# The first attention of a hybrid decoder layer: value products with tokens in the partitions

## What was changed

The value product of each 128x128 tile is turned round: the exps are the weights and 65 columns (64 values and a column of ones) move, so tokens lie in the partitions of the result and the sum is column 64 of each. VectorE takes the reciprocal of 128x4 sums and multiplies; TensorE then transposes four 128x128 tiles for each pair of heads, and VectorE copies them out. Score groups are up to 1024 columns wide (160 of them), with two PSUM buffers instead of four. Blocks go by pairs of heads. `dve_der2` comes in block 30 instead of after block 21.

```diff
-                groups, blocks = [], []
-                for h in range(8):
+                groups, blocks, last_group = [], [], []
+                for c in range(4):
                     for qb in range(4):
-                        b = len(blocks)
-                        blocks.append((h, qb))
-                        for j in range(4 * qb + 1):
-                            groups.append((h, b, [(j, 0, 512, 0)]))
-                        groups.append((h, b, [(4 * qb + 1, 0, 384, 128)]))
-                        groups.append((h, b, [(4 * qb + 2, 0, 256, 256), (4 * qb + 3, 256, 128, 384)]))
+                        for h in (2 * c, 2 * c + 1):
+                            b = len(blocks)
+                            blocks.append((h, qb))
+                            for j in range(0, 4 * qb, 2):
+                                groups.append((h, b, [(j, 0, 512, 0), (j + 1, 512, 512, 0)]))
+                            groups.append((h, b, [(4 * qb, 0, 512, 0), (4 * qb + 1, 512, 384, 128)]))
+                            groups.append((h, b, [(4 * qb + 2, 0, 256, 256), (4 * qb + 3, 256, 128, 384)]))
+                            last_group.append(len(groups) - 1)
...
+                NSB, NPT = 2, 3
+
                 def scores(g):
-                    return PS[g % 4]
+                    return PSALL[:, 1024 * (g % 2): 1024 * (g % 2 + 1)]
...
-                def v_ones(h, j):
-
-                    o = j * 768 + (h // 2) * 192 + (h % 2) * 64
-                    return VA[:, o:o + 128]
+                def v_one(h, j):
+                    return VA[:, j * 528 + h * 66: j * 528 + h * 66 + 65]
+
+                def transposes_after(g):
+
+                    for n in range(15):
+                        if g == last_group[2 * n + 1] + 2:
+                            return n
+                    return None
...
-                RD = [BCE[:, i * 512:(i + 1) * 512] for i in range(2)]
+                RD = sbt(ph, "RD", 8, F32)
+                OB = [VA[:, 8448 + i * 512: 8960 + i * 512] for i in range(2)]
+                TPS = PS[6].bitcast(BF16)
                 ROWS = BCE[:].bitcast(BF16)
-                PT = [PTA[:, i * 512:(i + 1) * 512] for i in range(5)]
+                PT = [PTA[:, i * 1024:(i + 1) * 1024] for i in range(3)]
...
-                    pool.memset(VAF[:, :, 32:64], BF16_ONE_PAIR).then_inc(s_ones, 1)
+                    pool.memset(AP(VA, NVA, 64, [[66, 128], [1, 1]]), 1.0).then_inc(s_ones, 1)
...
-                    for g in range(4):
+                    for g in range(NSB):
                         pe_scores(g)
                     for g in range(len(groups)):
-                        if g + 4 < len(groups):
-                            pe_scores(g + 4)
+                        if g + NSB < len(groups):
+                            pe_scores(g + NSB)
                         pe_pv(g)
                         if mod_due(g):
                             pe_mod(16 + g // 5, 7)
+                        n = transposes_after(g)
+                        if n is not None:
+                            pe_ot(n)
+                    pe_ot(15)
+
+                def pe_ot(n):
+                    pe.wait_ge(s_on, 2 * n + 2)
+                    if n:
+                        pe.wait_ge(s_ota, n)
+                    for u in range(4):
+                        i = pe.matmul(TPS[:, u * 128:(u + 1) * 128], OB[n % 2][:, u * 128:(u + 1) * 128], ident_b,
+                                      is_transpose=True)
+                    i.then_inc(s_ott, 1)
...
-                    if g >= 4:
-                        pe.wait_ge(s_exp, g - 3)
-                    if g == 72:
+                    if g >= NSB:
+                        pe.wait_ge(s_exp, g - NSB + 1)
+                    if g == last_group[7] + 1:
                         pe.wait_ge(s_aug[1], 192)
...
@@ -417,13 +441,15 @@
                 def pe_pv(g):
                     h, b, tiles = groups[g]
                     pe.wait_ge(s_exp, g + 1)
+                    q_tile = 4 * blocks[b][1]
                     for j, off, nq, q0 in tiles:
-                        if j == 0 and b >= 3:
-                            pe.wait_ge(s_on, b - 2)
-                        last = (q0 == 384)
-                        i = pe.matmul(PS[4 + b % 3][:, q0:q0 + nq], v_ones(h, j), PT[g % 5][:, off:off + nq],
-                                      start=(j == 0), stop=last, skip_group_check=True)
-                        if last:
+                        if j == 0 and b >= 2:
+                            pe.wait_ge(s_on, b - 1)
+                        for u in range(q0 // 128, (q0 + nq) // 128):
+                            o = off + u * 128 - q0
+                            i = pe.matmul(PS[4 + b % 2][:, u * 65:(u + 1) * 65], PT[g % NPT][:, o:o + 128], v_one(h, j),
+                                          start=(j == 0 and u == 0), stop=(j == q_tile + u), skip_group_check=True)
+                        if q0 == 384:
                             i.then_inc(s_o, 1)
...
-                            act.activation(AP(VA, NVA, tt * 768, [[192, 4], [128, 2], [1, 64]]),
-                                           AP(PSALL, 4096, (tt % 4) * 512, [[128, 4], [64, 2], [1, 64]]), AF.Copy).then_inc(s_va, 1)
+                            act.activation(AP(VA, NVA, tt * 528, [[66, 8], [1, 64]]),
+                                           AP(PSALL, 4096, (tt % 4) * 512, [[64, 8], [1, 64]]), AF.Copy).then_inc(s_va, 1)
                     for g in range(len(groups)):
                         act.wait_ge(s_s, g + 1)
-                        act.activation(PT[g % 5][:, 0:width(g)], scores(g)[:, 0:width(g)], AF.Exp).then_inc(s_exp, 1)
+                        act.activation(PT[g % NPT][:, 0:width(g)], scores(g)[:, 0:width(g)], AF.Exp).then_inc(s_exp, 1)
...
+
+                def dve_ot(n):
+                    c, qb = n // 4, n % 4
+                    dve.wait_ge(s_ott, n + 1)
+                    dve.tensor_copy(OT[:, c * 2048 + qb * 512: c * 2048 + (qb + 1) * 512], TPS[:, 0:512]).then_inc(s_ota, 1)
...
                     for b, (h, qb) in enumerate(blocks):
-                        c, p0, ob = h // 2, (h % 2) * 64, PS[4 + b % 3]
+                        n, ob, rd = b // 2, (4 + b % 2) * 512, (b % 2) * 4
                         dve.wait_ge(s_o, b + 1)
-                        if b == 0:
-                            dve.wait_ge(s_aug[0], 64)
-                            dve.wait_ge(s_aug[1], 192)
-                        dve.reciprocal(RD[b % 2][p0:p0 + 64, :], ob[64 - p0:128 - p0, :]).then_inc(s_rd, 1)
+                        dve.reciprocal(RD[:, rd:rd + 4], AP(PSALL, 4096, ob + 64, [[65, 4]])).then_inc(s_rd, 1)
                         dve.wait_ge(s_rd, b + 1)
-                        dve.tensor_tensor(OT[p0:p0 + 64, c * 2048 + qb * 512: c * 2048 + (qb + 1) * 512],
-                                          ob[p0:p0 + 64, :], RD[b % 2][p0:p0 + 64, :], ALU.mult).then_inc(s_on, 1)
-                        if b == 21:
+                        if h % 2 == 0 and n >= 2:
+                            dve.wait_ge(s_ott, n - 1)
+                        dve.tensor_tensor(AP(VA, NVA, 8448 + (n % 2) * 512 + (h % 2) * 64, [[128, 4], [1, 64]]),
+                                          AP(PSALL, 4096, ob, [[65, 4], [1, 64]]), AP(RD, 8, rd, [[1, 4], [0, 64]]),
+                                          ALU.mult).then_inc(s_on, 1)
+                        if h % 2 == 0 and n:
+                            dve_ot(n - 1)
+                        if b == len(blocks) - 2:
                             dve_der2()
+                    dve_ot(15)
...
```

More of the change, by code:

```diff
@@ L20 @@
 NVA = 16 * 768
-BF16_ONE_PAIR = 1.0 + 0x3F80 / 2.0 ** 23
 C_C = 0
@@ L208, in build_nc @@
                 s_on = sem("dve_o")
+                s_ott = sem("pe_o_transposed")
+                s_ota = sem("dve_ot")
                 G_CS, G_END = 20, 24
-                groups, blocks = [], []
-                for h in range(8):
+                groups, blocks, last_group = [], [], []
+                for c in range(4):
                     for qb in range(4):
-                        b = len(blocks)
-                        blocks.append((h, qb))
-                        for j in range(4 * qb + 1):
-                            groups.append((h, b, [(j, 0, 512, 0)]))
-                        groups.append((h, b, [(4 * qb + 1, 0, 384, 128)]))
-                        groups.append((h, b, [(4 * qb + 2, 0, 256, 256), (4 * qb + 3, 256, 128, 384)]))
+                        for h in (2 * c, 2 * c + 1):
[6 more added lines that the diff above has]
+                            last_group.append(len(groups) - 1)
                 def mod_due(g):
                     return g % 5 == 1 and g // 5 < 32
+                NSB, NPT = 2, 3
                 def scores(g):
-                    return PS[g % 4]
+                    return PSALL[:, 1024 * (g % 2): 1024 * (g % 2 + 1)]
                 def width(g):
                     return sum(t[2] for t in groups[g][2])
```

(12 more changed lines are left out.)

## What the kernel has to compute

```python
def fox_attention(q, k, v, log_f):
    F = jnp.cumsum(log_f.astype(jnp.float32), axis=-1)
    ...
    for i in range(S // Q_BLOCK):
        q0, q1 = i * Q_BLOCK, (i + 1) * Q_BLOCK
        s = jnp.einsum('bhqd,bhkd->bhqk', q[:, :, q0:q1], k[:, :, :q1]).astype(jnp.float32) * scale
        s = s + F[:, :, q0:q1, None] - F[:, :, None, :q1]
        ...
        p = jax.nn.softmax(s, axis=-1)
        outs.append(jnp.einsum('bhqk,bhkd->bhqd', p.astype(v.dtype), v[:, :, :q1]))
```

## Where the time went without the edit

| | before |
|---|---|
| time, median of 2 runs | 1056.09 us (1055.67 to 1056.52) |
| profiled execution: time, span of the slowest core | 1055.68 us, 1054.1 us |
| spans of the 8 cores | 1047.0 to 1054.1 us |
| busy share of the span: PE, DVE, ACT, POOL | 88%, 64%, 50%, 28% |
| attention stage, first score to the next stage's first matmul | 154.4 to 316.9 us |
| exps L488 | 288, 137.3 us busy |
| reciprocals L607 | 32, mean 3355 ns, 107.4 us busy |
| score matmuls L409, value matmuls L424 | 320 of each, 110.0 and 108.5 us busy |

### Its profile

The page is one execution under the profiler, slowest core; times in us unless marked ns, Lnnn a source line. Parts: engine busy times, 40 slices in busy tenths (PEclk is TensorE's granted clock), DMA queues, the critical chain, the costliest instruction groups (busy, mean ns, idle before and its releaser), DMA issues.

```text
span 1054.1 us, 15846 instructions; the slowest of 8 cores (1047.0 to 1054.1 us)
## 1 busy us (share of the span) xinstructions
PE 926.0 (88%) x5237; PEld 444.4 (42%) x5237; DVE 671.2 (64%) x740; ACT 527.2 (50%) x849; POOL 298.0 (28%) x283
## 2 busy tenths in 40 slices
PE   0669999999589976976797799999999999999997
PEld 0224445554234343444343344444444444444443
DVE  6445537999586676868588477777777777222222
ACT  1135448999484554556589444445445445111111
POOL 5010011210003472465155245554433343100000
PEclk9979999999798988989899799999999999999999
DMA  9975018893703500214578155445322220243331
GB/s 176 178 194 113 2 24 121 113 132 30 1 1 55 116 2 11 31 16 67 169 235 256 30 80 80 79 72 80 60 41 40 40 34 7 85 151 104 120 119 61
DMA packets 40269, 87.75 MB, mean 83 GB/s; under 512 B 7840, under 2 KB 8096, under 8 KB 39936
## 3 DMA queue, kind: packets, MB, share of 16 engines
q0 software_dynamic: 21456, 41.59, 26.2%
q1 hardware_dynamic: 18736, 45.15, 16.0%
HBM read 111.12 MB, written 16.79 MB: 121 GB/s over the span
## 4 chain that ended last, share of the span: by engine, by line
PE 72%; DVE 8%; DMA 8%; issue 4%; ACT 4%; POOL 2%; SPq 1%; another core or an unknown queue 1%; DVEq 0%; ACTq 0%; POOLq 0%
PE ps L1304 29%; PE ps L1380 14%; PE ps L797 6%; PE ps L409 5%; PE ps L424 5%; PE ps L331 3%; DMA sb_wa<-wada 3%; PE ps L809 2%; PE ps L339 2%; DMA sb_OT<-xT 2%; DVE sb_BCE L607 2%; DVE sb_Ym L1089 1%; PE ps L1207 1%; DMA sb_FW<-wtv 1%; DMA x1s<-sb_x1C 1%
## 5 line engine op out<-in xcount | busy, mean ns | idle before, releaser
L1304 PE MATMUL ps<-sb_BIGA,sb_AR 128*128 128x512 bf16 x1408 | 305.8, 380 | 0.0
L1337 DVE SCALAR_TENSOR_TENSOR sb_AR<-ps,sb_smalls,sb_AR 128x1024 f32<-128x1024 f32 (+2 forms) x176 | 225.7, 1283 | 87.8 <-ACT sb_AR L1313 77.6
L1304 PEld LDWEIGHTS ps<-sb_BIGA,sb_AR 128*128 128x128 bf16 x1408 | 138.3, 98 | 167.2 <-issue 2.2
L1313 ACT ACTIVATE sb_AR<-ps,sb_smalls 128x1024 f32<-128x1024 f32 x88 | 106.0, 1205 | 158.9 <-PE ps L1304 158.9
L1380 PE MATMUL ps<-sb_wd,sb_G 128*128 128x512 bf16 x704 | 152.1, 379 | 0.0
L488 ACT ACTIVATE sb_ptf<-ps 128x512 bf16<-128x512 f32 (+1 forms) x288 | 137.3, 732 | 19.8 <-remote 9.6
L607 DVE RECIPROCAL sb_BCE<-ps 64x512 f32<-64x512 f32 x32 | 107.4, 3355 | 36.6 <-DMA sb_KZ<-sb_BCE 17.5
L409 PE MATMUL ps<-sb_AR,sb_KZ 128*128 128x512 bf16 (+1 forms) x320 | 110.0, 355 | 13.8 <-ACT sb_ptf L488 12.5
L1291 POOL TENSOR_TENSOR sb_G<-sb_AR 128x2048 bf16<-128x2048 f32 x22 | 99.7, 4531 | 71.8 <-DVE sb_AR L1337 71.8
L424 PE MATMUL ps<-sb_ptf,sb_VA 128*128 128x512 bf16 (+1 forms) x320 | 108.5, 356 | 2.7 <-DVE sb_OT L609 2.4
L1380 PEld LDWEIGHTS ps<-sb_wd,sb_G 128*128 128x128 bf16 x704 | 68.9, 98 | 83.1
(11 more groups left out here) (169 smaller groups left out, 1112.0 us busy)
## 6 DMA issues: line engine op xcount, KB each, us to landing
sb_AR<-wup POOLq DMA_DIRECT2D x44, 256.0 KB, 3.9
sb_wa<-wada POOLq DMA_DIRECT2D x36, 256.0 KB, 5.1
sb_OT<-xT SPq DMA_DIRECT2D x4, 2048.0 KB, 18.1
sb_xtC<-x SPq DMA_DIRECT2D x16, 512.0 KB, 5.8
x1s<-sb_x1C SPq DMA_DIRECT2D x16, 512.0 KB, 6.4
sb_BIGA<-x1s SPq DMA_DIRECT2D x16, 512.0 KB, 5.0
out<-sb_BIGA SPq DMA_DIRECT2D x16, 512.0 KB, 3.5
sb_FW<-wfm POOLq DMA_DIRECT2D x24, 256.0 KB, 5.5
```

The costliest lines, as they stand in the source:

```text
L1304: ii = pe.matmul(PS[4 * (w % 2) + blk], W[w % 4][:, kc * 128:(kc + 1) * 128], hblk(kc, blk), start=(kc == 0), stop=(kc == 7))
L1313: act.activation(ACC[w % 3][:, hf * 1024:(hf + 1) * 1024], PSALL[:, o + hf * 1024: o + (hf + 1) * 1024], AF.Identity, bias=smalls[:, C_FCB ...
L1337: dve.scalar_tensor_tensor(ACC[w % 3][:, lo:hi], PSALL[:, o + lo - sh: o + hi - sh], smalls[:, C_FCW + ch * 3 + tap: C_FCW + ch * 3 + tap ...
```

## On the chip

New time over old: 1.0142, so slower.

The kernel after takes 1070.65 us (median of 7 runs), the kernel before 1055.31 us beside it (6 runs). The ratio is 1.0142, with a 95% interval of 1.0129 to 1.0155: slower by about 15 us. One of the seven runs, of 1203.25 us, had half of its cores at a lower clock, and the ratio leaves it out.

What follows compares the result with a forecast made beforehand. ScalarE and TensorE were taken to run without gaps in steady attention, TensorE dropping just below ScalarE after. 8 - 8 + 2.6 + 3.5 + 15.5 - 7 gave about 15 us saved, hence 1041 us, range 1026 to 1055.

Steps and rivals of the forecast that it cites:

- 8 us from fewer exps: Attention stage, ScalarE: 288 exps become 160, each saving about 65 ns of fixed time, 8 us in all.
- 8 lost to waits for scores: Attention stage: with only two score buffers, short groups alternating with long ones leave ScalarE waiting, priced at 8 us.
- 2.6 and 3.5 gained at the stage's ends: Attention stage: short reciprocals save 2.6 us at the start and about 3.5 us at the end.
- 15.5 gained because the store leaves the exps: Attention from 265.3 us: the element-wise modulation-row store moves to the last blocks, so its 15.5 us leave this stage.
- 7 given back in the next stage: Start of the next stage, where weights and new code are fetched: the moved store costs 7 us there.
- 65-column products would cost 30 to 54 us: Attention, TensorE: 1,088 value products at 27 to 50 ns take 30 to 54 us instead of some 58.
- The named way to end slower: 65-column products pay about 80 ns each, starving ScalarE, and the store costs 15.5 us next stage: about 1078 us; chance 0.06.

## Looking back

### Why the prediction was wrong

The forecast was 1041 us, 15 us faster; the measured kernel is 15 us slower, outside the range. The gain was a sum: 8 us from fewer exps, 8 lost to waits for scores, 2.6 and 3.5 gained at the stage's ends, 15.5 gained because the store leaves the exps, 7 given back in the next stage. Of the 30 us between forecast and measurement, 18 lie in the last term and 10 in the first four.

**The main cause is the store of the modulation rows, and the step that failed is "I take 7 us as given back".** The change makes the four stores (16 KB, in 4096 single elements) in block 30 of the attention instead of after block 21. There they meet the start of the mLSTM. With the store in 32-byte pieces and nothing else changed, the kernel after falls from a ratio of 1.0142 to 0.9880, and the first part of the mLSTM (from its first matmul to its first chunk weights) from 78.6 to 53.4 us: 25.2 us against the 7. Moving this store alone in the old kernel, by one number, makes that kernel slower by 0.63%, or 7 us, with 76.4 us in the same part. That is about half of the 15 us. The new attention, 4 us longer by itself (below), and the weight loads that its pace makes late, at most some 4 us, are of the size of the other half; no run adds them up. Under the exps the old kernel lost 16.6 us to the store; at the mLSTM's start it holds a 256 KB load (39.1 us instead of 3.0), the next weights (31.4 us instead of 3.9) and TensorE itself (14.58 us between two matmuls of one group). The 7 was a guess of the size with the mechanism in hand: the profile before showed 25.9 us with a DMA share of 0.72 at 1 GB/s, and nothing in it said that a stage which loads weights would suffer less than one that hardly loads. The largest loss that I named for it, 15.5 us, was too small as well. That the weight loads come later by the slower pace of the modulation columns is not the main cause: with their pace raised and the store left in place the kernel still took 1067.03 us, ratio 1.0098.

How the pieces work on others can be read from the queues of the kernel before, 258 to 292 us (packets, MB, share of 16 engines):

```profile
...
DMA packets 4162, 0.04 MB, mean 1 GB/s; under 512 B 4160, under 2 KB 4160, under 8 KB 4160
...
q1 hardware_dynamic: 4160, 0.02, 70.3%
q8 instruction: 1, 0.02, 2.2%
...
```

4160 packets carry 0.02 MB. The single packet of instructions on q8 took 2.2% of 16 x 34 = 544 us, some 12 us, where over the whole span 46 of them took 0.4% of 16 x 1054 us, about 1.5 us each. That fits exps and matmuls that stop with no engine to blame; that late instructions are what stopped them is argued from this, not shown. The Trainium skill says in "DMA: Bandwidth & Descriptors", Rules for kernel authors, that a non-contiguous last dimension lowers to one descriptor per element; the trace agrees, with 4160 packets for 4096 elements. The Trainium skill also says, in "DMA: Bandwidth & Descriptors", Issuing engines are not separate DMA queues, that DMAs from any engine end on the same 16 DMA engines; the load that was given ScalarE's queue and still took 33.41 us agrees.

**The 15.5 us from the store leaving the exps: right.** With the store's pieces widened and all else old, the old attention ended at 300.3 instead of 316.9 us, 16.6 us earlier. These are the slowest cores of two runs on two chips, and beside its own kernel before, at 1049.67 us, the whole kernel gained 10.6 us. With the store moved late the old attention ended at 302.6 us, 14.3 us earlier. In the new kernel, with the store put back under the exps, it cost 20 us.

**The rest of the attention, +6.1 us in the forecast (8 - 8 + 2.6 + 3.5), came out at about -4.** The comparison is of both kernels with the 32-byte store, from the first exp to the mLSTM's first matmul: 145.3 us for the old attention, 149.4 for the new. Two terms were off.

Fewer and wider exps saved 3.6 us of ScalarE (135.8 to 132.2 us busy), not 8. I took a fixed part of 65 ns per exp from the old ones and gave the new ones the same. The slope was right: the new exps take 1023 ns at 1024 columns and 487 at 384, 0.84 ns per column. At the 0.832 ns per column by which I had seen other instructions grow, (1023 - 597) / 512, the 139,264 score columns take 115.9 us; beyond that the old exps took 69 ns each and the new ones 102. Why the fixed part grew stays open. The Trainium skill, "ScalarE: Activation LUTs", What ACT_TABLE_LOAD costs, gives 186 ns + 0.833 ns per column and 93 ns of overlap; by that the 160 exps take an estimated 131 us (160 x 93 ns + 139,264 score columns x 0.833 ns), and the 288 old ones an estimated 143 us. The trace's 132.2 us agrees for the new exps; its 135.8 us for the old ones does not.

The waits for scores with two buffers were priced at 8 us and cost more. Between its exps ScalarE was idle for 14.5 us where it was idle for 3.4, and 2.0 of the 3.4 were the gap at the stage's start that the short reciprocals remove (priced at 2.6). Without that gap the idle time grew by 13.1 us. The shorter tail gave 3.4 us, as priced: 6.1 us from the last exp to the mLSTM's first matmul in the old kernel, 2.7 in the new. Together: 3.6 - 13.1 + 2.0 + 3.4 = -4.1.

**That 65-column products would cost 30 to 54 us and leave TensorE below ScalarE: right.** The timeline of the kernel after has them in eights:

```profile
...
300.99 0.41 PE L450 MATMUL ps<-sb_VA,sb_ptf 128*128 128x65 bf16 x8
...
```

Eight start and end within 0.41 us, of which one lasts 0.193, so they follow each other every 31 ns (1,088 of them: 34 us), and with the 32-byte store in both kernels TensorE's busy time in the stage is 126.7 us instead of 135.9. It was worth nothing, since ScalarE sets the pace of this stage: the old exps already ran 0.4705 us apart without a gap. The same holds for the reciprocals: 107.4 us of VectorE became 5.8, off the path but for the stage's start and tail.

**The named way to end slower** had the right place and the wrong first half. It asked for products of 80 ns each, which did not come. The store in its new place was enough to make the kernel slower: in the old kernel, moved alone, it cost 7 us.

So the new attention itself brought no gain: freed from the store it is 4 us longer than the old one. On eight cores each, with the 32-byte store, the stage took 149.3 to 150.3 us against 145.1 to 146.4; the old attention on the new one's chip, with its store moved late, took 145.1 to 147.2. The times of the whole kernels with the 32-byte store, 1044.40 and 1039.06 us, point the same way, though on two chips. Their ratios to the kernel before are 0.9880 (0.9854 to 0.9905) and 0.9891 (0.9870 to 0.9911); they look alike because the kernel before took 1055.76 us on the first chip and 1049.67 on the second; whether the store costs less on the second chip, no run shows.

What exactly is slow under the store stays open too: the engines' own handling of the pieces or the memory that takes them, from eight cores at once, and whether the number of pieces, their size of 4 bytes or their interleaving in memory does it. For the memory speaks that ScalarE in the kernel before stood still from 282.6 to 287.3 us, when the packets of its own core were over (DMA share 0.00 from 282 to 290 us); no run separates these.

### What to carry to other kernels

Price a DMA by how it is cut and not by its bytes: find every store or load of single elements and try to join its elements into longer pieces before tuning what runs beside it. Pieces of 32 bytes instead of 4 were worth 1.1% in the old kernel and 2.6% in the new, with the rows left in another order; putting them in order may cost something, which no run here shows. When an edit moves the release of a transfer, ask what the next stage wants from the DMA engines in the 40 us behind it, and let the estimate reach up to the transfer's full length, and not only to what the last victim lost: here 25.2 us against 16.6. And widening instructions on the bound engine at the cost of buffers can give back in waits more than it saves, here 13.1 us against 3.6: count the idle time at each change from narrow to wide groups. And where chips differ, compare the length of the changed stage on all cores before reading a ratio.

### What was not expected of the hardware

Four stores of 4 KB in single elements cost the old attention 16.6 us and the new one 20, and the mLSTM's start 25.2 us; a 256 KB load beside them took 39.1 us instead of 3.0. The same 16 KB in 32-byte pieces landed in a median of 1.5 us a store and cost nothing that shows. With a queue of its own the load still took 33.41 us. In one run VectorE stood still for 13.44 us while the store ran, more than 8 of them after the matmuls it needed had ended.
